# Root folded into the queries' input, one evacuation per bank, and VectorE in GpSimd's place in the softmax

### What does this kernel compute?

```python
def rmsnorm(x, g):
    return x * lax.rsqrt(jnp.mean(x * x, axis=-1, keepdims=True) + RMS_EPS) * g

def swa_layer(x, k, v, k_past, v_past, g_pre, g_post, w_qg, sinks, w_out, table):
    q, gate = jnp.split(rmsnorm(x, g_pre) @ w_qg, 2, axis=-1)
    # per head: scores over 256 keys, bias, mask, sink, softmax, times v
    s = einsum(q, k) * (1.0 / math.sqrt(HEAD_DIM)) + rel_bias(dist, table)
    s = jnp.where(valid, s, NEG_INF)
    m = jnp.maximum(jnp.max(s, axis=-1, keepdims=True), sk)
    p = jnp.exp(s - m)
    p = p / (jnp.sum(p, axis=-1, keepdims=True) + jnp.exp(sk - m))
    y = einsum(p, v) * jax.nn.silu(gate)
    return x + rmsnorm(y @ w_out, g_post)
```

### What was edited?

The root r1 is multiplied into x ahead of the product (xn, written once by VectorE), and the queries' input is built from xn in positions 5 and 6 of the key and value chunks and no longer in 3, 4 and 5. A bank's two halves are added by one reduce; the scale of the scores moves into the softmax's first instruction and the bias row. VectorE multiplies the probabilities and adds the mask of the halo, and GpSimd only loads the bias. Chunk 0 is loaded after the last quarter is rounded and is itself rounded by GpSimd. TensorE makes 14, 8 and 19 products of ones whose results nobody reads, in three places.

```diff
...
 OPEN = 3
-XQ_TILES = [range(0), range(0), range(0), range(0, 4), range(4, 10), range(10, KT), range(0), range(0)]
+XQ_TILES = [range(0), range(0), range(0), range(0), range(0), range(0, 7), range(7, KT), range(0)]
 X1_GROUPS = [slice(0, 1), slice(1, 2), *[slice(n, n + 2) for n in range(2, KT, 2)]]
...
     sbias = sb("sbias", [2 * NB, 4, OWN], where=z)
+    zl = ExitStack()
+    xn = sb("xn", [P, KT, W2], where=zl)
+    zl.close()
     pT = sb("pT", [P, 2, 2, 2, 2, OWN], where=z)
...
             load_quarter(n)
-        sp.wait_ge(S["w_used"], used(BLOCKS - 1, 1))
+        sp.wait_ge(S["w_hi"], BLOCKS * BQ)
         load_chunk(0)
...
             pool.tensor_tensor(lo, raw[:, n % RAWQ, :], hi.bitcast(F32), ALU.subtract).then_inc(S["w_split"], 1)
+        pool.wait_ge(S["w_used"], used(BLOCKS - 1, 1))
+        high(0)
         pool.wait_ge(S["w_used"], BLOCKS * 4 * NQ)
...
         def bias_load(g):
             if g >= 2:
-                pool.wait_ge(S["s_read"], 4 * (g - 2) + 4)
+                pool.wait_ge(S["s_read"], 4 * (g - 1))
             pool.dma_start(biasb[:, g % 2], bias_blk[g * 2 * NB:(g + 1) * 2 * NB].rearrange("h q k -> q h k"))\
...
-        def bias_halo(g):
-
-            pool.wait_ge(S[f"bias_in{g % 2}"], 16 * (g // 2 + 1))
-            part = biasb[:, g % 2, :, 0:OWN]
-            pool.tensor_scalar(part, part, halo[:, 0:1], None, ALU.add).then_inc(S["bias_ready"], 1)
-
-        def probabilities(n):
-
-            pool.wait_ge(S["rsum_ready"], n + 1)
-            for hf in range(2):
-                e = pp[:, n % PPR, hf, :]
-                op = pool.tensor_scalar(e, e, mx[:, 5 + n % 2, hf:hf + 1], None, ALU.mult)
-            op.then_inc(S["p_ready"], 1)
-
         bias_load(0)
-        bias_halo(0)
-        pool.wait_ge(S["c_used"], C_QG + 4)
-        bias_load(1)
-        for g in range(4):
-            for n in range(4 * g, 4 * g + 4):
-                probabilities(n)
-                if n == 1:
-                    bias_halo(1)
-            if g in (1, 2):
-                bias_halo(g + 1)
-            if g < 2:
-                bias_load(g + 2)
+        pool.wait_ge(S["c_used"], C_QG + 3)
+        for g in range(1, 4):
+            bias_load(g)
...
     def _(pe):
+        def keep_clock(bank, count):
+
+            for _ in range(count):
+                pe.matmul(ps[:, bank, 0:P], ones[:], ones[:], start=True, stop=True)
+
         def token_squares():
...
+        pe.wait_ge(S["ones_ready"], 1)
+        keep_clock(IB, 14)
         first_products()
...
+        keep_clock(1, 8)
         for s in range(6):
...
         token_sum(1, W1, SCORE_BANK)
+        keep_clock(IB, 19)
...
         def x1_tile(k):
...
                 act.wait_ge(S["c_used"], c - RING + 1)
-            if c == 0:
-                act.wait_ge(S["w_used"], used(BLOCKS - 1, 1))
             act.activation(wsp[c % RING][:, 0], wraw[c % RING][:], ACT.Copy).then_inc(S["c_hi"], 1)
...
         def y_high(i, m):
...
                 high_quarters(r + 12)
-                high(0)
                 conv_hi(i, 0)
...
                 act.wait_ge(S["x1_sum"], 1)
+            if n == OPEN + 2:
+                act.wait_ge(S["xn_ready"], 1)
             for k in XQ_TILES[n]:
-                act.activation(xq[:, k, 0, :], x1[:, k, OWN:W1], ACT.Copy, scale=prm[:, k, R_BPRE:R_BPRE + 1]).then_inc(S["xq_hi"], 1)
+                act.activation(xq[:, k, 0, :], xn[:, k, :], ACT.Copy, scale=prm[:, k, R_BPRE:R_BPRE + 1]).then_inc(S["xq_hi"], 1)
         act.wait_ge(S["kv_scaled"], 2 * KVT)
...
         dve.wait_ge(S["bias_mm"], 1)
-        dve.tensor_copy(brow, ps[0:NH, RB_, 0:BW]).then_inc(S["bias_sb"], 1)
+        dve.tensor_scalar(brow, ps[0:NH, RB_, 0:BW], float(HD) ** 0.5, None, ALU.mult).then_inc(S["bias_sb"], 1)
         dve.wait_ge(S["mask_in"], 64)
...
         def xq_low(k):
             dve.wait_ge(S["xq_hi"], k + 1)
-            dve.scalar_tensor_tensor(out=xq[:, k, 1, :], in0=x1[:, k, OWN:W1], scalar=prm[:, k, R_BPRE:R_BPRE + 1], in1=xq[:, k, 0, :].bitcast(F32),
+            dve.scalar_tensor_tensor(out=xq[:, k, 1, :], in0=xn[:, k, :], scalar=prm[:, k, R_BPRE:R_BPRE + 1], in1=xq[:, k, 0, :].bitcast(F32),
                                      op0=ALU.mult, op1=ALU.subtract).then_inc(S["xq_lo"], 1)
...
         def times_r0(tiles):
...
                 inverse_root(r1[:], 4)
+            if n == OPEN + 1:
+                dve.tensor_tensor(xn[:], x1[:, :, OWN:W1], r1[:, OWN:W1].unsqueeze(1).broadcast_to([P, KT, W2]), ALU.mult)\
+                    .then_inc(S["xn_ready"], 1)
             for m in SCALE_KV[n]:
...
             for e in range(2):
-                op = dve.tensor_tensor_reduce(pp[:, n % PPR, e, :], score_part(n, e), biasb[:, g % 2, e * 4 + n % 4, :], 1.0, NEG,
+                op = dve.tensor_tensor_reduce(pp[:, n % PPR, e, :], score_part(n, e), biasb[:, g % 2, e * 4 + n % 4, :], HD ** -0.5, NEG,
                                               ALU.add, ALU.max, mx[:, 0, e:e + 1])
...
         def softmax_out(n):
...
-            rsum = mx[:, 5 + n % 2, :]
+            rsum = mx[:, 5, :]
             dve.wait_ge(S["p_exp"], n + 1)
-            if n >= 2:
-                dve.wait_ge(S["p_ready"], n - 1)
             own.link(dve.tensor_tensor(rsum, mx[:, 3, :], mx[:, 4, :], ALU.add))
-            dve.reciprocal(rsum, rsum).then_inc(S["rsum_ready"], 1)
+            own.link(dve.reciprocal(rsum, rsum))
+            for e in range(2):
+                s = pp[:, n % PPR, e, :]
+                op = dve.tensor_scalar(s, s, rsum[:, e:e + 1], None, ALU.mult)
+            op.then_inc(S["p_ready"], 1)
+
+        def bias_halo(g):
+
+            dve.wait_ge(S[f"bias_in{g % 2}"], 16 * (g // 2 + 1))
+            part = biasb[:, g % 2, :, 0:OWN]
+            dve.tensor_scalar(part, part, halo[:, 0:1], None, ALU.add).then_inc(S["bias_ready"], 1)
...
         def sample_queries(g):
...
         def sample_max(g):
...
             dve.wait_ge(S["sbias_in"], 32)
-            own.link(dve.tensor_tensor_reduce(sp_[:], ps[0:2 * NB, SB, 0:OWN], sbias[:, g, :], 1.0, NEG, ALU.add, ALU.max, sx[:, 0:1]))
+            own.link(dve.tensor_tensor_reduce(sp_[:], ps[0:2 * NB, SB, 0:OWN], sbias[:, g, :], HD ** -0.5, NEG, ALU.add, ALU.max, sx[:, 0:1]))
             own.link(dve.scalar_tensor_tensor(out=sx[:, 1:2], in0=sx[:, 0:1], scalar=-1.0, in1=nsks[:, g:g + 1], op0=ALU.mult, op1=ALU.min))
...
         def add_parts(out, c):
...
             psum = ps[:, chunk_bank(c), 0:2 * W2]
-            own.link(dve.tensor_copy(out, psum[:, W2:2 * W2]))
-            own.link(dve.tensor_tensor(out, psum[:, 0:W2], out, ALU.add))
+            dve.tensor_reduce(out, psum.rearrange("p (a n) -> p n a", a=2), mybir.AxisListType.X, ALU.add).then_inc(S["c_read"], 1)
+            dve.wait_ge(S["c_read"], c + 1)
...
                 add_parts(s, c)
-                dve.scalar_tensor_tensor(out=s, in0=s, scalar=HD ** -0.5, in1=r1[:, OWN:W1], op0=ALU.mult, op1=ALU.mult).then_inc(S["c_read"], 1)
-                dve.wait_ge(S["c_read"], c + 1)
                 dve.sem_inc(S["q_ready"], 1)
...
                 add_parts(s, c)
-                dve.tensor_tensor(s, s, r1[:, OWN:W1], ALU.mult).then_inc(S["c_read"], 1)
-                dve.wait_ge(S["c_read"], c + 1)
                 dve.sem_inc(S["gs_ready"], 1)
...
                     softmax_out(4 * g + p - b - 1)
+                if p == b:
+                    bias_halo(g)
                 if b <= p < b + 4:
...
             add_parts(o[:, n, 0:W2], c)
-            dve.sem_inc(S["c_read"], 1)
             if n:
...
```

More of the change, by code:

```diff
@@ L238, in program @@
              "pt_read o_done o_read th_ready silu_done q_ready smp_q smp_pe smp_dve smp_act y2_ready y2_hi y2_lo y_final y_out "
-             "setup_done diag_act rsum_ready o_gain eps_ready").split()
+             "setup_done xn_ready diag_act o_gain eps_ready").split()
     S = {n: ctx.enter_context(nc.semaphore(n)) for n in names}
```

### What did one profiled run look like?

The page is one execution under the profiler, slowest core; times in us unless marked ns, Lnnn a source line. Parts: engine busy times, 40 slices in busy tenths (PEclk is TensorE's granted clock), DMA queues, the critical chain, the costliest instruction groups (busy, mean ns, idle before and its releaser), DMA issues.

```text
span 964.9 us, 16107 instructions; the slowest of 8 cores (954.8 to 964.9 us)
## 1 busy us (share of the span) xinstructions
PE 923.3 (96%) x6608; PEld 905.0 (94%) x6608; DVE 646.1 (67%) x961; ACT 514.6 (53%) x816; POOL 290.7 (30%) x191
## 2 busy tenths in 40 slices
PE   5999999999999999999999979999899999999995
PEld 5999999999999999999999868999899888998995
DVE  5978493672862943844835858644996888888694
ACT  5943736436337246355355275544675675756571
POOL 1016273362361542532634500000101363433000
PEclk9999999999999999999999979999899989999998
DMA  8723044244243342321412493996169976566561
GB/s 243 228 77 111 19 114 107 75 106 109 61 117 85 93 110 71 103 73 55 117 60 76 117 322 115 282 245 215 51 255 215 289 262 248 190 219 232 182 241 45
DMA packets 45738, 143.13 MB, mean 148 GB/s; under 512 B 4493, under 2 KB 13637, under 8 KB 36192
## 3 DMA queue, kind: packets, MB, share of 16 engines
q1 hardware_dynamic: 34128, 126.10, 42.2%
q0 software_dynamic: 2064, 6.99, 3.7%
q10 hardware_dynamic: 9472, 9.01, 3.0%
HBM read 136.67 MB, written 9.61 MB: 152 GB/s over the span
## 4 chain that ended last, share of the span: by engine, by line
PE 86%; DVE 7%; ACT 3%; DMA 1%; issue 1%; POOL 1%; DVEq 0%; SPq 0%; ACTq 0%
PE ps L480 41%; PE ps L544 15%; PE ps L537 13%; PE ps L469 9%; PE ps L500 5%; DVE wsp L1230 2%; DMA raw<-in_w_a 1%; ACT wsp L782 1%; PE ps L631 1%; PE ps L650 1%; POOL qsp L384 1%; DVE pp L1377 1%; DVE h L1211 0%; PE ps L640 0%; DVE gb L1467 0%
## 5 line engine op out<-in xcount | busy, mean ns | idle before, releaser
L480 PE MATMUL ps<-xh,qsp 128*128 128x342 f32 (+1 forms) x1856 | 348.8, 310 | 2.5 <-POOL qsp L384 2.4
L480 PEld LDWEIGHTS ps<-xh,qsp 128*128 128x128 f32 x1856 | 298.6, 189 | 3.3 <-POOL qsp L384 3.1
L384 POOL TENSOR_TENSOR qsp<-raw,qsp 128x512 fp32r<-128x512 f32 x116 | 196.0, 1699 | 302.7 <-ACT qsp L721 301.0
L480 PE MATMUL ps<-xl,qsp 128*128 128x342 f32 (+1 forms) x928 | 214.5, 309 | 0.0
L1230 DVE TENSOR_TENSOR wsp<-wraw,wsp 128x2048 fp32r<-128x2048 f32 x71 | 163.9, 2310 | 50.3 <-ACT wsp L782 49.1
L782 ACT ACTIVATE wsp<-wraw 128x2048 fp32r<-128x2048 f32 x71 | 135.7, 1913 | 92.8 <-PE ps L544 46.6
L480 PEld LDWEIGHTS ps<-xl,qsp 128*128 128x128 f32 x928 | 161.2, 189 | 0.0
L721 ACT ACTIVATE qsp<-raw 128x512 fp32r<-128x512 f32 x128 | 78.3, 626 | 133.6 <-PE ps L480 91.6
L537 PE MATMUL ps<-yh,wsp 128*128 128x258 f32 x768 | 142.5, 286 | 6.7 <-DVE yl L1306 4.9
L544 PE MATMUL ps<-xq,wsp 128*128 128x260 f32 x1024 | 131.4, 288 | 0.0
L544 PEld LDWEIGHTS ps<-xq,wsp 128*128 128x128 f32 x1024 | 126.2, 191 | 4.9 <-issue 4.8
(11 more groups left out here) (203 smaller groups left out, 948.8 us busy)
## 6 DMA issues: line engine op xcount, KB each, us to landing
wraw<-in_w_b SPq DMA_DIRECT2D x72, 1024.0 KB, 6.3
raw<-in_w_a SPq DMA_DIRECT2D x128, 256.0 KB, 3.3
xland<-in_x_t SPq DMA_DIRECT2D x16, 513.0 KB, 13.4
raw<-in_w_ri SPq DMA_DIRECT2D x16, 256.0 KB, 3.0
bias_blk<-bias_row ACTq DMA_DIRECT2D x8, 512.0 KB
biasb<-bias_blk POOLq DMA_DIRECT2D x4, 1024.0 KB, 10.8
y_s<-csp ACTq DMA_DIRECT2D x14, 258.0 KB, 4.1
x<-in_x_t POOLq DMA_DIRECT2D x1, 2064.0 KB, 29.6
```

The lines of the kernel that those rows point to most:

```text
L384: pool.tensor_tensor(lo, raw[:, n % RAWQ, :], hi.bitcast(F32), ALU.subtract).then_inc(S["w_split"], 1)
L480: op = pe.matmul(ps[:, bank + g, 0:c.stop - c.start], qsp[:, RANK[x] % NQ, wp, k % QK, :], x_part(xp, k, c), start=(k == 0 and n == 0), st ...
```

### What were the times without the change?

| | |
|---|---|
| profiled execution | 966.7 us; span of its slowest core 964.9 us, the others 954.8 to 960.7 |
| busy: TensorE, VectorE, ScalarE, GpSimd | 923.3, 646.1, 514.6, 290.7 us |
| chain that ended last | PE 86%, DVE 7%, ACT 3%, DMA 1%, issue 1%, POOL 1% |
| TensorE's longest waits | 10.9 us before its first product, 4.9 before the first product of x1 |
| GpSimd multiplies probabilities | 32 instructions, 1442 ns each |
| first matmuls, 10.9 to 15 us | 15 in 4.05 us; 21 in the 3 us from 17 us on |

### What happened to the run time?

Change in run time: -0.55%.

The changed kernel takes 959.59 us (median of 12 runs, 956.71 to 961.81) against 965.41 us before (median of 11 runs); the ratio is 0.9945 with a 95% interval of 0.9928 to 0.9961, about 5.3 us less. The profiled run has spans of 951.9 to 958.5 us.

A forecast was written before the change was run, and what follows sets the result against it. TensorE was taken to bound the kernel. From about 968 us, -4 - 1.5 + 1.5 + 1 - 2 - 0.5 = -5.5 us gave a forecast of 963 us, range 951 to 974.

The forecast's parts named there:

- an assumed level of 968: Starting time for the forecast's sum, about 968 us, from the profiled 966.7 and the lower timed run of 969.02.
- the 1 us set down for a fall of the clock there: At the queries' start: 1 us added for a possibly low clock after TensorE's idle time of about 4 us.
- Queries and gates, 2 us off: Queries: one reduce saves VectorE about half a microsecond per bank, probabilities and masks return most, shorter path fills gaps; 2 us off.
- the shorter path from scores to turned probabilities: In the queries: without GpSimd's 1.4 us for each half, some gaps fill; counted within the 2 us off.
- TensorE busy for 77.76 of 79 us of the gate chunks: Where the change acts: TensorE bounds the kernel; work taken from VectorE or GpSimd is worth only what TensorE waits for.
- The first layer's end, 4 us off: Block 7: last raw weights no longer load behind chunk 0, whose rounding leaves ScalarE, which fed the gates late; 4 us off.
- The start, 1.5 us off: Kernel start: 14 idle products may raise the clock before the first real product, but end some microseconds earlier; 1.5 us off.
- The half clock at the keys, 2.5 us off: After the first token sum: 19 idle products save about 2.5 us of half clock, which the queries' input gives back.
- The queries' input: Ahead of the queries: VectorE finishes near 731, 1.5 us later than TensorE began before, with TensorE idle about 4 us.
- The end, 0.5 us off: At the kernel's end: 0.5 us off, with no mechanism given.

### Why was the prediction right on the time and wrong on where it came from?

The forecast was 963 us, 5.5 us under an assumed level of 968; measured were 959.59 us and a ratio of 0.9945, about 5.3 us under a kernel before that ran at 965.41. That the sum came out is in good part luck. By the stages the first layer's end gave 1.3 us of the 4 forecast, the start none of 1.5; the keys with the wait behind them lost 0.7 and not 1.5, and the 1 us set down for a fall of the clock there did not come; the queries and gates gave 2.3 for 2; and the end with the second output gave 1.9 for 0.5.

**The main cause** is VectorE's time in the 32 query and gate chunks. With the root ahead of the product and one reduce per bank alone, on the kernel before, the ratio was 0.9955 (0.9939 to 0.9970), against 0.9945 (0.9928 to 0.9961) for the whole change; with that part alone taken back from the change it was 1.0091 (1.0041 to 1.0141). It comes so near to the whole because the other three parts nearly cancel: the place of chunk 0 and the idle products give about 1 us each, and the softmax on VectorE takes them back. With the softmax's products back on GpSimd and the rest changed, the mean span of the cores over all runs was 6.33 us under the kernel before on the same chip (950.82 to 957.15), the largest gain that was measured in this way; for the root and the reduce alone it was 3.12. The stage's length goes up with VectorE's busy time in it, over eight kernels (means of eight cores, us; of cores 0 to 3 without the idle products):

| in the query and gate chunks | VectorE busy | TensorE waits | stage |
|---|---|---|---|
| root ahead, softmax on GpSimd, nothing else changed | 120.5 | 1.3 | 155.0 |
| the change with its softmax back on GpSimd | 120.6 | 0.6 | 153.9 |
| the change | 129.4 | 2.5 | 156.4 |
| the change with chunk 0 in its old place | 129.4 | 1.7 | 156.0 |
| the change without the idle products | 129.4 | 2.0 | 155.5 |
| the kernel before | 132.8 | 3.8 | 158.7 |
| the change with an unused instruction of 0.42 us per chunk | 138.7 | 5.8 | 160.7 |
| the change with the root behind the product | 141.6 | 8.7 | 164.9 |

Where the stage has the same instructions, 120.5 us of VectorE or 129.4, the profiles differ by about 1 us; the steps between the groups are read with that. That VectorE's time is a cause, and not only goes along, is shown by the unused instruction: nothing waits for its result, and the stage grew by 4.3 us. Whether the longer path of copy, add and multiply has a price beside its time was not separated.

Point by point:

- **Queries and gates, 2 us off: right in size, wrong in its parts.** The forecast had the reduce save half a microsecond per bank, the softmax's products return most of it, and the shorter path from scores to turned probabilities fill gaps. The root and the reduce save 8.5 us with the softmax on VectorE (164.9 to 156.4), and 3.7 with it on GpSimd and nothing else changed (158.7 to 155.0). Moving the softmax's products to VectorE costs 1 to 2.5 us: 2.5 from one profile to the other (153.9 to 156.4), 1.5 between the means of the two and the three profiles in the table, and about 2.3 in the mean spans over all runs (950.82 us with the products on GpSimd, 953.05 and 953.20 on VectorE in two kernels on the same chip that each lack another part worth about 1 us). With GpSimd at a mean of 1500 ns a product TensorE waited 0.2 us for them on core 0 in the whole stage. So the shorter path was worth nothing, and that part of the change is a loss. The Trainium skill, Perfetto Trace Analysis, Optimizing Scalar/DVE Operations, says that where VectorE is saturated, giving work to ScalarE or even GpSimd may make sense; the loss agrees, though VectorE was not saturated over the stage, at 129.4 of 156.4 us.
- **TensorE busy for 77.76 of 79 us of the gate chunks, so only its waits are to be won: misread.** Core 0 shows it over the whole stage: before, TensorE was busy for 156.46 of the stage's 159.90 us at a mean clock of 0.98; with the root ahead and the softmax on GpSimd, nothing else changed, for 153.17 of 153.40 at 1.00. Of the 6.5 us between them only 3.2 were waits (159.90 - 156.46 less 153.40 - 153.17). The other 3.3 had counted as busy time, and the clock accounts for nearly all of it (156.46 x 0.02 = 3.1, an estimate). By the mean of the cores the waits are a larger part, 2.5 of 3.7 us. The Trainium skill, Perfetto Trace Analysis, Identifying the Most-Contended Engine, says that matmul busy time is no good measure of how near a kernel is to its limit, because pipelined instructions look smaller in the trace; these rows agree on the measure, for another reason, the lowered clock.
- **The first layer's end, 4 us off: the mechanism was right, its worth was given back.** The forecast let the first output chunk's weights, chunk 0, load later and out of the way of the last raw weights. These came sooner and the gates began earlier; up to the first output chunk 3.5 us were won. But y (the layer's result, read back) and chunks 1 and 2 stand behind chunk 0 in the queue: chunk 2 landed 1.9 us later than before, ScalarE waited 2.1 us for it (4.53 on one core) where it had not waited, and the 16 output chunks took 2.2 us more. With the load and rounding of chunk 0 put back alone the ratio was 0.9948 (0.9934 to 0.9961), the same as with them. The step that failed counted the transfer that gets out of the way and not the ones that stand behind it.
- **The start, 1.5 us off: nothing.** The forecast had 14 idle products raise the clock ahead of the first real one. On seven of eight cores the granted clock was back at 0.50 to 0.58 over the first 4 us of real products, the idle ones having ended 2.4 to 5.8 us before. On core 5, where it was 1.00, the first 12 real products took 2.12 us and not 3.76, and a lead of 1.6 us at the 60th was 0.7 at the 576th. By the mean of the cores the lead was 0.2 us at both, no more than profiles of the same instructions differ by there. On core 0 the DMA engines are busy for 0.98 of the time from 9 to 30 us in both profiles. That the arrival of x and the weights takes back part of such a lead is read from this row; no run tested it.
- **The half clock at the keys, 2.5 us off: 1.0.** The forecast had 19 idle products keep the clock up over the wait ahead of the keys, and they did. Without the idle products the first 6 us there ran at 0.50 of the clock and the stage took 48.8 us against 47.9. At the full clock TensorE was busy for 2.15 of 3.00 us on core 0, waiting for VectorE's tiles of x1, the second layer's input.
- **The queries' input: the mechanism right, the size too large.** The forecast had VectorE finish its chain of halves, the 2.3 us multiply and 16 residues some 1.5 us later than TensorE used to begin, with TensorE idle for about 4 us before. The multiply took 2.32 us and TensorE waited 1.6 us, on every core. The wait was shorter than forecast because the keys came only 1.0 us sooner and VectorE finished 0.7 us later, not 1.5; and the clock did not fall in it.
- **The end, 0.5 us off:** 0.8 after the last chunk, and 1.1 us in the second output that the forecast did not name; with the root and the reduce alone they are 0.5 and 1.1, with copy and add put back the second output's gain goes. The second output's gain belongs to the one reduce, as the root does not act there; what shortened the end was not separated.

The total of the idle products is bounded by time and not settled: without them the ratio's interval, 0.9948 to 1.0047, is too wide, the mean span is still 4.10 us under the kernel before, and the 1 us is read from the stages alone. Which of the two, the root ahead or the one reduce, is worth more was not separated; the unused instruction says that time saved on VectorE is worth a third to a half of itself there.

### What carries over to other kernels?

Before work is moved to the faster engine, ask which engine's instruction queue sets the pace of the stage: here 350 ns on VectorE cost more than a mean of 1500 ns on GpSimd. An unused instruction added to that queue measures the price of its time directly, here about a third of the instruction's length. And an early transfer that is moved back has to be followed to the transfers that stand behind it in its queue: 3.5 us won at one border were 2.2 us lost in the next stage.

### What was not expected of the hardware?

In the kernel without idle products TensorE was busy for 0.05 us from 667 to 670 us and came back at a granted clock of 0.50; through the 1.57 us wait ahead of the queries the clock held at 1.00, though the forecast had allowed 1 us for its fall; and of eight cores that made the same 14 idle products at the start, one kept a clock of 1.00 over the first 4 us of real products and seven did not. The same product of 128x256 elements took 350 ns on VectorE and a mean of 1500 ns on GpSimd, and the mask of 128x1024 elements 752 against 3841 ns. GpSimd's means mix two kinds: with the softmax back on GpSimd 174 of its 256 products on the eight cores took 0.91 to 0.97 us and 81 took 2.4 to 3.1, and these 81 overlapped VectorE's subtraction for the low half of the weights, 2.3 us long, for 2.1 us on average; the shortest masks took 2.85 us. The other way there is little of it: VectorE's low half took 2287 ns in the queries of the changed kernel, with GpSimd nearly idle, and 2311 ns with the softmax back on GpSimd, which was then busy for 65.71 us of the stage.
